# The down weights of the experts are issued from ScalarE's queue instead of the sync queue

**Profiler page.** One profiled execution on the slowest core, in us unless ns is written; L12 is line 12 of the kernel. 1 busy time (PEld: TensorE's weight loads), 2 busy tenths in 40 slices (PEclk: granted clock), 3 DMA queues, 4 the chain that ended last, 5 costly groups with the idle time before them and its releaser, 6 DMA issues.

```text
span 1954.0 us, 17953 instructions
## 1 busy us (share of the span) xinstructions
PE 1545.7 (79%) x7566; PEld 845.4 (43%) x7566; DVE 489.3 (25%) x896; ACT 208.2 (11%) x449; POOL 140.1 (7%) x152
## 2 busy tenths in 40 slices
PE   4999998898588789855987777887878787877770
PEld 3787777677466433343332323232323232323220
DVE  0724566476444111234000000000000000000007
ACT  0013210110153100010000000000000000000010
POOL 2100010110110000000000000000000000000000
PEclk9999999999898889956999998989999999999995
DMA  9975486785789696313999999999999999999963
GB/s 277 313 235 184 159 266 195 214 254 155 292 309 377 241 384 255 129 45 132 405 406 407 407 407 409 414 407 412 414 407 412 398 407 390 403 405 407 405 268 136
DMA packets 218818, 612.67 MB, mean 314 GB/s; under 512 B 19217, under 2 KB 145713, under 8 KB 160529
## 3 DMA queue, kind: packets, MB, share of 16 engines
q1 hardware_dynamic: 192352, 503.55, 68.7%
q0 software_dynamic: 16960, 84.76, 11.5%
q10 hardware_dynamic: 9416, 23.08, 3.2%
HBM read 607.70 MB, written 36.42 MB: 330 GB/s over the span
## 4 chain that ended last, share of the span: by engine, by line
DMA 44%; PE 16%; DVE 4%; SPq 1%; issue 0%; ACT 0%; POOLq 0%; DVEq 0%; ACTq 0%
DMA arena<-in_w_up 42%; PE ps L1666 6%; PE ps L1723 6%; PE ps L1740 1%; PE ps L1669 1%; PE ps L1683 1%; DVE arena L1644 1%; SPq L1365 1%; PE ps L1678 1%; DMA arena<-in_w_o 1%; DMA arena<-y_rows 0%; DVE arena L1646 0%; DVE arena L1503 0%; DVE arena L1652 0%; DVE arena L1504 0%
## 5 line engine op out<-in xcount | busy, mean ns | idle before, releaser
L1723 PE MATMUL ps<-arena 128*64 128x512 f32 x2048 | 504.0, 642 | 184.7 <-DMA arena<-in_w_up 183.4
L642 PE MATMUL ps<-arena 128*128 128x264 f32 x1664 | 389.4, 393 | 29.1 <-DMA arena<-in_w_in 29.1
L1723 PEld LDWEIGHTS ps<-arena 128*64 128x64 f32 x2048 | 171.5, 147 | 516.0 <-issue 514.0
L642 PEld LDWEIGHTS ps<-arena 128*128 128x128 f32 x1664 | 318.1, 194 | 84.9 <-issue 28.0
L1624 DVE TENSOR_TENSOR arena<-arena,ps 64x512 f32<-64x512 f32 x32 | 22.1, 692 | 903.7 <-ACT arena L1453 903.7
L1740 PE MATMUL ps<-arena 128*64 128x512 f32 x1024 | 228.5, 599 | 16.5 <-ACT arena L1455 16.5
L1740 PEld LDWEIGHTS ps<-arena 128*64 128x64 f32 x1024 | 71.1, 137 | 150.2 <-issue 129.2
L1666 PE MATMUL ps<-arena 128*128 128x512 f32 x256 | 117.1, 611 | 13.8 <-DMA arena<-in_w_o 13.8
L1405 POOL DMA_INDIRECT y_rows<-arena,keep x32 | 32.1, 1002 | 927.8 <-ACT arena L1460 927.8
L1453 ACT ACTIVATE arena<-ps 64x512 f32<-64x512 f32 x32 | 18.9, 589 | 636.6 <-PE ps L1723 636.6
L1666 PEld LDWEIGHTS ps<-arena 128*128 128x128 f32 x256 | 48.4, 194 | 81.9 <-issue 81.9
(11 more groups left out here) (380 smaller groups left out, 894.8 us busy)
## 6 DMA issues: line engine op xcount, KB each, us to landing
arena<-in_w_gate SPq DMA_DIRECT2D x128, 1024.0 KB, 28.5
arena<-in_w_up SPq DMA_DIRECT2D x128, 1024.0 KB, 29.2
arena<-in_w_down SPq DMA_DIRECT2D x128, 1024.0 KB, 29.4
arena<-in_w_in SPq DMA_DIRECT2D x52, 1024.0 KB, 6.9
arena<-in_w_o SPq DMA_DIRECT2D x16, 1024.0 KB, 14.5
arena<-in_w_cmp_k POOLq DMA_DIRECT2D x8, 512.0 KB, 7.0
arena<-in_w_cmp_v POOLq DMA_DIRECT2D x8, 512.0 KB, 7.0
arena<-in_win_k SPq DMA_DIRECT2D x8, 512.0 KB, 6.0
```

The costliest lines, as they stand in the source:

```text
L642: last = pe.matmul(ps[:, n % 2, 0:T], ring[:, n % FRONT_SLOTS, k, :], x[:, k, :], start=(k == 0), stop=(k == KT - 1))
L1723: last = [pe.matmul(ps[BS * u:BS * u + BS, 0, :], xs[:, k, :], ring[:, slots[u], kk * CHUNK:(kk + 1) * CHUNK], start=(k == 0), stop=(k == ...
```

**Timings so far.**

| what | value |
|---|---|
| time, median of 3 runs | 1953.94 us (1948.2 to 1954.58) |
| the profiled execution's own time | 1955.87 us |
| its span | 1954.0 us |
| TensorE (PE) busy | 1545.7 us, 79% of the span |
| ScalarE (ACT) busy | 208.2 us, 11% |
| bytes moved by DMA, mean rate | 612.67 MB, 314 GB/s |
| queue q1 (the sync engine's) | 503.55 MB, 68.7% of 16 engines' span |
| queue q10 | 23.08 MB, 3.2% |
| chain that ended last, by engine | DMA 44%, PE 16%, DVE 4% |
| largest group in that chain | DMA arena<-in_w_up, 42% of the span |
| loads of down weights | 128 of 1024 KB, median 29.4 us from issue to landing |

**Task.**

```python
def _hmoe(x, w_group, b_group, w_expert, b_expert, w_gate, w_up, w_down):
    ...  # routing: a group of 4 by argmax, the top two experts of its 8, gates
    def expert_block(args):
        xb, e = args
        hb = jax.nn.silu(xb @ w_gate[e]) * (xb @ w_up[e])
        return hb @ w_down[e]
    yb = lax.map(expert_block, (buf.reshape(n_blk, MOE_BLOCK, d), blk_e))
    y = yb.reshape(-1, d)[dest] * gate.reshape(-1)[order][:, None].astype(xt.dtype)
    return jnp.zeros_like(xt).at[tok].add(y).reshape(shp)

def _post_block(x, feats, w_o, ln1_g, ln1_b, moe, ln2_g, ln2_b):
    h = _layer_norm(DEEPNORM_ALPHA * x + feats @ w_o, ln1_g, ln1_b)
    return _layer_norm(DEEPNORM_ALPHA * h + _hmoe(h, *moe), ln2_g, ln2_b)
```

**Modification.** The sync engine still loads all twelve chunks of expert 0, and for every later expert the eight of gate and up. ScalarE loads the four down chunks of expert e + 1 right behind the SiLU of expert e. It adds no wait for these: before that SiLU it has waited for `used` to reach the count after all gate and up chunks of expert e, and this is one more than the last of the four slots asks for. The loads of overflow blocks (`NE + i`) stay on the sync queue.

```diff
             for e in range(NE):
-                for j in range(12):
+                for j in range(12 if e == 0 else 8):
                     c = n_wo + 12 * e + j
                     if c >= NSLOT:
                         sp.wait_ge(S["used"], c - NSLOT + 1)
...
             def expert(e):
                 act.wait_ge(S["used"], n_wo + 12 * e + 8)
                 A.activation(hb[BS:P, :], ps[0:BS, 0, :], ACT.Silu).then_inc(S["d_sil"], 1)
+                if e + 1 < NE:
+                    for j in range(8, 12):
+                        s, _ = chunk_slot(e + 1, j)
+                        act.dma_start(ring[:, s], wd[e + 1, :, j - 8, :]).then_inc(full[s], 16)
                 act.wait_ge(S["d_ht"], e + 1)
                 A.copy(hs, ps[:, 1, 0:4 * BS].rearrange("p (k s) -> p k s", s=BS)).then_inc(S["d_hs"], 1)
```

**Outcome.** Change in run time: +0.93%.

The changed kernel takes 1975.35 us (median of 4 runs, 1972.06 to 1981.64) against 1954.26 us before (4 runs, 1948.2 to 1961.99). The ratio is 1.0093 with a 95% interval of 1.0058 to 1.0129: it is 0.9% slower. The profiled execution took 1976.77 us, with a span of 1975.0 us.

What follows compares the result with a forecast made beforehand. The prediction took DMA, at 408 GB/s, to bound the kernel from the third expert on. A 4.5 us gap plus up to 10.3 us at the end gave at most 14.8, taken as 13 us: 1967 us, range 1952 to 1976.

Steps and rivals of the forecast that it cites:

- DMA bounds the stage and keeps its pace: Middle of the expert stage: all 16 engines busy at 408 GB/s, no byte fewer moved, so the pace should stay.
- the sum: Whole expert stage: 4.5 us of idle engines plus 10.3 us at the end, 14.8 us at most; 13 us taken.
- A gap in the loads at the start: Start of the expert stage: engines run dry near 921 us and idle until about 925.5, some 4.5 us never regained.
- The last pair lands behind all twelve chunks: End of the stage: last gate and up pair moves by up to four chunks, 10.3 us, with 14.8 us of work uncovered.
- That discount: Total cost: since the two queues' sharing may be uneven, 13 us was taken instead of at most 14.8 us.
- ScalarE's issues: ScalarE's queue: four down-load issues at about 0.4 us each fit into its wait for the transposes.

**Why the prediction was right in direction and short in size.**

The main cause of the measured outcome is the order in which chunks land. With one queue an expert's four down chunks of 1 MB came behind its eight of gate and up; with two queues they share the DMA engines and come among them, so each expert's last gate and up pair, on which SiLU and the down products wait, lands up to four chunks later. With the down loads of the last four experts alone on ScalarE's queue, the kernel took 1973.75 us against 1956.25, and its last gate and up pair started 10.7 us later into the expert stage (the time from the first gate and up product to the end of the last down product). With the whole change it took 1975.35 us against 1954.26, and its stage 14.7 us longer. Below, lateness is how much later into the stage something comes than in the kernel before; experts are numbered 0 to 31.

- **DMA bounds the stage and keeps its pace.** The prediction had the middle unchanged at 408 GB/s. It nearly was. Rates over the last third of the stage (us 650 to 960 of it) are 403 GB/s before and 399 after, and the lateness of an expert's SiLU grew from 14.7 to 16.2 us between experts 9-14 and 21-26. In a kernel with two queues for 29 experts the rate was 398, in one with a single queue 403. This drift of 2 to 3 us was not in the sum. The four stretches are of the kernel before, of the change, of the kernel with one queue whose down loads are released as late as in the change, and of the change with the down loads of expert 1 and the last expert back on the sync queue:

```profile
1556.65:1866.65 310.00, 240.45 (x1120) 91.54 (x1122) 19.16 (x20) 19.65 (x29) 16.61 (x17) 0.94 1.01 403
```

```profile
1561.33:1871.33 310.00, 242.22 (x1120) 88.51 (x1116) 17.25 (x18) 19.77 (x28) 18.54 (x19) 0.88 1.01 399
```

```profile
1560.33:1870.33 310.00, 244.95 (x1114) 93.55 (x1116) 18.80 (x20) 19.65 (x29) 16.63 (x17) 0.92 1.01 403
```

```profile
1564.30:1874.30 310.00, 242.31 (x1106) 88.20 (x1102) 17.25 (x18) 19.78 (x28) 18.54 (x19) 0.87 1.01 398
```

- **A gap in the loads at the start, forecast at 4.5 us.** It is there: the issues pause for 7 us, and over 20 us at the start of the stage the engines move 1.12 MB less than before, 2.7 us at 408 GB/s. So the term was too large. The prediction had the engines idle until about an us after the end of ScalarE's first SiLU. But ScalarE's first three down loads were issued at 927.57 us, 0.9 ahead of the SiLU's start (928.51), and the sync queue's next load at 927.16: it asks for the gate and up chunks of expert 0 alone, and not, as the prediction read it, for a down chunk. With the late release alone, on one queue, the kernel took 1960.49 us against 1957.37, a ratio of 1.0008 (0.9984 to 1.0032); its last SiLU was 4.4 us late in the one profile, a slower clock in the first expert included.

- **The last pair lands behind all twelve chunks, forecast at up to 10.3 us.** The size held. With one queue the last gate and up pair started at 979.76 us of the stage and the last down chunk landed at 989.5. With the down loads of the last four experts on ScalarE's queue the last up chunk landed at 990.4, and its pair started 10.7 us later than before. The prediction then took 13 us instead of 14.8 in all, since the sharing might be uneven. That discount was the wrong step: the sharing is even. From 1216 to 1224 us of the changed kernel's trace ScalarE's queue moved 1.70 MB and the sync engine's 1.60. The Trainium skill describes such sharing in "DMA: Bandwidth & Descriptors", in its section "Queues, rings and completion order": each DMA engine goes round the queues for which it has work, a packet at a time, and ScalarE and the sync engine each own one such queue on the same 16 engines. The measured shares agree with that.

- **Where that cost arises.** The prediction told it as an event of the last expert. In the changed kernel it is paid in the first expert that DMA paces: the SiLU of expert 3 is 13.3 us late, and the others carry on about as much. The sum is the same, as only the end of the stage counts, but the remedy isn't. With the last expert alone put back on the sync queue the kernel still took 1970.87 us against 1957.37, because TensorE was the limit there: it needs 23.3 us for an expert against DMA's 32, and could make up for 7.3 us in that one. With expert 1 and the last four put back it took 1959.49 us against 1956.25.

- **A cost that wasn't in the sum.** Waiting for one late pair instead of four makes most waits 4 to 7.7 us long; the granted clock falls (over one such pair it averaged 0.60 of full speed), and the pair takes some 6 us instead of 3.65. In the kernel with the last four experts on ScalarE's queue this was 2.6 us of the end. In the changed kernel's own last expert the wait was 2.4 us and the pair took 3.65, so there nothing of it reached the end.

- **ScalarE's issues** were forecast to fit into its wait for the transposes: four take about 2 us, and in expert 27 the down products began 8.4 us after the start of the last gate and up pair, of which that slow pair itself was 6. The 2.4 us that are left are the 2.3 of the kernel before, so the issues cost nothing there.

Of the 21.1 us between the medians the stage explains 14.7 us: about 10 for the order, 2.7 for the gap by its bytes, and the 2 that are left for the drift, an estimate. The same comes from the landings: the last pair of the changed kernel started at 994.53 us of the stage, 5.0 us behind the 989.5 at which the last chunk of all had landed before, and these 5.0 are gap and drift. That the prediction's full sum, 14.8 us, is so near the measured 14.7 is luck in part: its gap was 1.8 us too large, and about as much drift was missing. The rest of the measured 21.1 lies ahead of and behind the stage in the profiled pair (4.7 and 1.6 us). The part ahead is scatter between executions as far as the other profiles tell; the interval of the ratio alone is 11 to 25 us.

**What to carry to other kernels.**

Where DMA was the bound here, a second queue added no rate (399 GB/s against 403 late in the stage); it changed the order of arrival. One queue filled in the order of use is itself a schedule, and to move part of it to another queue is to interleave it. Before splitting loads, ask which load gates the longest chain of work behind it, and whether it will now arrive later. The lateness arises once and stays as long as that order does: most of it came back only where the last four experts were loaded through one queue again.

**What the runs showed that was not expected.**

- Two queues moved about 1% fewer bytes per us than one late in the stage (398 to 401 GB/s against 403, both single-queue kernels at 403), with the engines' busy share at 1.00 to 1.01 in all. Early in the stage they were level (407 to 408 against 406 to 407). Why is open; no run here takes it apart.
- The first down products of the stage took 7.09 us in the profiles of before and after and 9.7 to 9.9 in five of the six others, at a lower granted clock. Together with the four matmuls behind it this moved the next SiLUs by about 4 us. Where the loads kept to one queue with the old release, it had faded to 1 us by expert 9.
- The engines don't finish together. In the last 4.8 us before the last up chunk landed, in the kernel with the last four experts on ScalarE's queue, their mean busy share was 0.19. The share had begun to fall before the last pair started in the kernel with one queue too: 0.77 over the ten us ahead of it. So the last chunks seem to wait for a few slow engines, though no row here names them, and 2.57 us for a chunk holds only where all are busy.
